# Inverse norms of queries and keys from the first phase, keys kept feature-major, and new borders of the scan

## What was changed

The sums of squares are made for five pairs of feature tiles instead of four, so for the keys too. Late in the first stage they are read back as one flat block, GpSimd makes all inverse roots, and they are stored. Attention loads keys feature-major straight into the window and one load repeats the inverse roots over the partitions; one VectorE instruction scales the window in place. Key rows are made only for the last two tiles, which are outputs. At the scan's start the first group of step 1 goes ahead of the last weight parts, and its loads are reordered; at its end the final states are copied and stored by ScalarE. The output projection makes the first weight in two halves, after the first half of the first rows.

```diff
-        Q_PAIRS, CONV_FIRST, CONV_PAIRS = 4, 6, 6
+        Q_PAIRS, CONV_FIRST, CONV_PAIRS = 5, 6, 6
...
+                if p == PASSES - 1 and i == 7:
+                    sp.wait_ge(sums_out, 64 * Q_PAIRS * PASSES)
+                    sp.dma_start(qk_flat, flat_rows(io.qk_sums)).then_inc(sums_back, 16)
                 if p == PASSES - 1 and i == 14:
+                    sp.wait_ge(qk_ready, 1)
+                    sp.dma_start(flat_rows(io.qk_rstd), qk_flat).then_inc(rstd_out, 16)
...
+            pool.wait_ge(sums_back, 16)
+            pool.tensor_scalar(qk_flat, qk_flat, 1.0 / HEAD, EPS, ALU.mult, ALU.add).then_inc(qk_means, 1)
+            pool.wait_ge(qk_means, 1)
+            pool.tensor_tensor(qk_flat, qk_flat, half[:, :].to_broadcast([P, FLAT]), ALU.pow).then_inc(qk_ready, 1)
...
+            def load_k(m, slot):
+                t = TokenTile(m)
+                after(sp, S["scores"], NKV * m - NKV)
+                after(sp, S["k_carried"], m - 1)
+                for h in range(2):
+                    sp.dma_start(k_win[slot][h * HEAD:(h + 1) * HEAD, :, CHUNK:CHUNK + t.n],
+                                 io.proj[T_K:T_K + 2, :, bass.ds(t.col, t.n)]
+                                 .rearrange("t (j d) n -> d (t j) n", d=HEAD)).then_inc(k_in[slot], 16)
+                sp.dma_start(k_rstd[slot][:, :, 0:t.n],
+                             io.qk_rstd[NH:NH + NKV, bass.ds(t.col, t.n)].partition_broadcast(P))\
+                    .then_inc(k_in[slot], 16)
...
-            def key_norms(m, slot):
-                pool.wait_ge(S["k_mean"], m + 1)
-                pool.tensor_tensor(k_stat[:, 2, :], k_stat[:, 1, :], half[:, 0:NKV], ALU.pow).then_inc(S["k_rstd"], 1)
...
-            def key_rows(m, slot):
-                act.wait_ge(S["kr_ready"], m + 1)
-                after(act, S["k_scaled_r"], m)
-                act.activation(k_rows[:, :, :], x2[:, 0:2 * P].rearrange("p (h d) -> p h d", d=HEAD), ACT.Copy)\
-                    .then_inc(S["k_copied"], 1)
-                after(act, S["k_summed"], m)
-                act.activation(k_sq[:, :, :], x2[:, 0:2 * P].rearrange("p (h d) -> p h d", d=HEAD), ACT.Square)\
-                    .then_inc(S["k_squared"], 1)
...
-            def key_window(m, slot):
-                t = TokenTile(m)
-                act.wait_ge(S["kd_ready"], m + 1)
-                after(act, S["scores"], NKV * (m - 1))
-                at_col = 0 if t.sample else CHUNK
-                act.activation(k_win[:, slot, :, at_col:at_col + P], x1[:, :].rearrange("p (g n) -> p g n", g=NKV),
-                               ACT.Copy).then_inc(S["k_win_ready"], 1)
...
-            def key_sums(m, slot):
-                dve.wait_ge(S["k_squared"], m + 1)
-                dve.tensor_reduce(k_stat[:, 0, :], k_sq[:, :, :], AX.X, ALU.add).then_inc(S["k_summed"], 1)
-                dve.wait_ge(S["k_summed"], m + 1)
-                after(dve, S["k_rstd"], m)
-                dve.tensor_scalar(k_stat[:, 1, :], k_stat[:, 0, :], 1.0 / HEAD, EPS, ALU.mult, ALU.add)\
-                    .then_inc(S["k_mean"], 1)
-
             def key_scale(m, slot):
-                t = TokenTile(m)
-                lo = CHUNK if t.sample else 0
-                dve.wait_ge(S["k_rstd"], m + 1)
-                dve.wait_ge(S["k_copied"], m + 1)
-                dve.tensor_tensor(k_scaled[lo:P, :, :], k_rows[lo:P, :, :], spread(k_stat[lo:P, 2, :], HEAD), ALU.mult)\
-                    .then_inc(S["k_scaled_r"], 1)
-                dve.wait_ge(S["k_scaled_r"], m + 1)
-                if t.sample:
-                    dve.wait_ge(S["stored_cache"], 16)
-                dve.tensor_tensor(k_norm[lo:P, :, :], k_scaled[lo:P, :, :],
-                                  kw[lo:P, :].unsqueeze(1).to_broadcast([P - lo, NKV, HEAD]), ALU.mult)\
-                    .then_inc(S["k_norm_r"], 1)
-                dve.wait_ge(S["k_norm_r"], m + 1)
-                if t.sample:
-                    dve.wait_ge(S["cache_k_in"], 32)
-                after(dve, S["kd_ready"], m)
-                dve.tensor_tensor(k_twice[:, :, :, :], k_norm[:, :, :].unsqueeze(2).to_broadcast([P, NKV, 2, HEAD]),
-                                  qw8.unsqueeze(1).unsqueeze(1).to_broadcast([P, NKV, 2, HEAD]), ALU.mult)\
-                    .then_inc(S["k_twice_r"], 1)
-
-            def query_means(m, slot):
-                t = TokenTile(m)
-                dve.wait_ge(S["ssq_ready"], m + 1)
+
+                t = TokenTile(m)
+                at = slice(CHUNK, CHUNK + t.n)
+                dve.wait_ge(k_in[slot], arrived(m, slot, 3))
+                if isinstance(m, int) and m >= TILES - 1:
+                    after(dve, S["ko_ready"], m - TILES + 1)
+                    dve.scalar_tensor_tensor(k_out[:, :, 0:t.n], k_win[slot][0:HEAD, :, at], kw[0:HEAD, :],
+                                             k_rstd[slot][0:HEAD, :, 0:t.n], ALU.mult, ALU.mult)\
+                        .then_inc(S["k_out_ready"], 1)
+                    dve.wait_ge(S["k_out_ready"], m - TILES + 2)
+                dve.scalar_tensor_tensor(k_win[slot][:, :, at], k_win[slot][:, :, at], kq,
+                                         k_rstd[slot][:, :, 0:t.n], ALU.mult, ALU.mult).then_inc(S["k_win_ready"], 1)
...
-            def keys_values(m, slot):
-
-                t = TokenTile(m)
-                pe.wait_ge(kv_in[slot], arrived(m, slot, 2))
-                after(pe, S["branch_ready"], 2 * (m - 3))
-                for i in range(2):
-                    mm = pe.transpose(x2[:, i * P:(i + 1) * P], k_raw[slot][:, i, :], ident)
-                mm.then_inc(S["kr_ready"], 1)
-                after(pe, S["k_win_ready"], m)
+            def values_turned(m, slot):
+
+                t = TokenTile(m)
+                pe.wait_ge(v_in[slot], arrived(m, slot))
+                after(pe, S["v_ready"], m)
+                if t.sample:
+                    pe.wait_ge(S["k_rows_ready"], 1)
                 for w in range(t.chunks):
                     for i in range(2):
                         mm = pe.transpose(x1[:, (2 * w + i) * P:(2 * w + i + 1) * P],
                                           v_raw[slot][:, i, w * CHUNK:w * CHUNK + P], ident)
                 mm.then_inc(S["vt_ready"], 1)
...
-            def keys_turned(m, slot):
-                pe.wait_ge(S["k_twice_r"], m + 1)
...
-                    mm = pe.transpose(x1[:, g * P:(g + 1) * P],
-                                      k_twice[:, g, :, :].rearrange("p a d -> p (a d)"), ident)
-                mm.then_inc(S["kd_ready"], 1)
...
             load_feat(1, 1)
-            load_acs(1)
-            for q in range(4, KT):
+            for q in range(4, RAWS):
                 load_w(q)
             load_g(0, 0)
+            load_acs(1)
+            load_w(RAWS)
+            load_feat(2, 0)
+            load_w(RAWS + 1)
             load_acs(2)
...
-                if not (isinstance(m, int) and m == TILES):
+                if has_prev(m, 2) and not (isinstance(m, int) and m == TILES):
                     load_feat(m + 1, 1 - slot)
...
+            act.wait_ge(S["yg_ready"], 2 * TILES + 2)
+            act.wait_ge(S["ylo_ready"], 2 * TILES + 2)
+            act.wait_ge(S["yhi_ready"], 2 * TILES + 2)
+            act.wait_ge(S["ysq_ready"], 2 * TILES + 2)
+            for i in range(4):
+                act.wait_ge(S["final_turned"], i + 1)
+                act.activation(final[:, i, :], (x_ps, y_ps)[i % 2][:, :], ACT.Copy).then_inc(S["final_copied"], 1)
+                act.wait_ge(S["final_copied"], i + 1)
+                act.dma_start(io.new_state[i // 2].rearrange("(k p) n -> p k n", p=P)[:, (i % 2) * 4:(i % 2) * 4 + 4, :],
+                              final[:, i, :].rearrange("p (k n) -> p k n", k=4)).then_inc(S["final_out"], 16)
...
                 square_sums(0)
+                first_group(1, 1)
                 for q in range(4, KT):
                     low_w(q)
...
-                inter(m, slot, 0)
-                update(m, 0)
-                skipped(m, slot, 0)
+                if has_prev(m, 2):
+                    first_group(m, slot)
...
-            for i in range(4):
-                dve.wait_ge(S["final_turned"], i + 1)
-                if i == 0:
-                    dve.wait_ge(S["ss_ready"], TILES + 1)
-                    dve.wait_ge(S["ylo_ready"], 2 * TILES + 2)
-                dve.tensor_copy(final[:, i, :], (x_ps, y_ps)[i % 2][:, :]).then_inc(S["final_copied"], 1)
-                if i == 1:
-                    gate_out(TILES, 0, 0)
+            gate_out(TILES, 0, 0)
...
-            high_w(0)
-            high(0)
+            high(0, (0,))
+            first_high_w(0)
+            first_high_w(1)
+            high(0, (1,))
...
-            low_w(0)
-            low(0)
+            low(0, (0,))
+            first_low_w(0)
+            first_low_w(1)
+            low(0, (1,))
...
+                        if t == 0 and right == W11:
+                            for part in range(2):
```

(148 more changed lines are left out.)

151 lines of the change are left out of this document (72 added, 79 removed).

## The program it belongs to

```python
def rmsnorm(x, w):
    y = xf * lax.rsqrt(jnp.mean(xf * xf, axis=-1, keepdims=True) + EPS)
    return (y * w.astype(jnp.float32)).astype(x.dtype)
...
    h = rmsnorm(x, norm_w)
    q, k, v, z_a, xbc, z_b, dt_raw, g_a, g_b = jnp.split(h @ w_in, split_points(SPLITS), axis=-1)
    q = rmsnorm(q.reshape(bsz, T, N_HEADS_A, HEAD_DIM), q_norm_w)
    k = rmsnorm(k.reshape(bsz, T, N_KV_A, HEAD_DIM), k_norm_w)
...
        attn = swa_prompt(q, k, v, rel_table, sinks)     # window: this chunk of 64 and the one before
...
    y, h_last = ssd_scan(xs, dt, a, bm, cm, h0)
    y = y + d_skip.astype(jnp.float32).reshape(N_GROUPS, HEADS_PER_GROUP, 1) * xs.astype(jnp.float32)
    y = y.reshape(bsz, T, D_SSD).astype(x.dtype) * jax.nn.silu(z_b)
    y = rmsnorm(...)
    o_a = (attn * jax.nn.silu(z_a)) @ w_o_attn
    o_b = y @ w_o_ssd
    merged = jax.nn.sigmoid(g_a) * o_a + jax.nn.sigmoid(g_b) * o_b
    x = x + (merged @ w_out).astype(x.dtype)
    return x, new_k, new_v, new_conv, h_last
```

## The kernel as it stood

| what | value |
|---|---|
| median of 3 runs | 2149.63 us |
| profiled execution | 2152.68 us (span 2151.0 us) |
| TensorE matmul (PE) busy | 2051.1 us, 95% |
| VectorE (DVE) busy | 1636.1 us, 76% |
| ScalarE (ACT) busy | 1177.5 us, 55% |
| GpSimd (POOL) busy | 468.8 us, 22% |
| matmul 128x352 of the first stage, L1076 into x_ps | x1008, mean 326 ns |

### Its profile

How to read it: one execution, slowest core, us unless ns; L and a number is a source line. 1 busy time by engine, 2 the same in 40 slices (tenths; PEclk the granted TensorE clock), 3 DMA queues, 4 the chain that set the end, 5 groups by cost and what they waited for, 6 DMA issues and landing times. The chain is left out here.

```text
span 2151.0 us, 38127 instructions
## 1 busy us (share of the span) xinstructions
PE 2051.1 (95%) x12867; PEld 1849.3 (86%) x12867; DVE 1636.1 (76%) x2894; ACT 1177.5 (55%) x2541; POOL 468.8 (22%) x490
## 2 busy tenths in 40 slices
PE   5999999999999999999999689999977999997999
PEld 4999999999999999999999667777756778875887
DVE  6778887797889679799976466666547888895774
ACT  6446665554666556466655456556556666643221
POOL 1000000000000000000000155555525777772000
PEclk8999999999999999999999789999998999999999
DMA  6344443334444334333455334444366575666442
GB/s 127 110 127 146 146 160 118 134 125 137 145 146 142 124 133 131 116 119 133 152 166 172 118 96 128 116 110 136 97 206 173 152 219 181 192 176 230 129 171 88
DMA packets 340158, 307.82 MB, mean 143 GB/s; under 512 B 72985, under 2 KB 300129, under 8 KB 340001
## 3 DMA queue, kind: packets, MB, share of 16 engines
q1 hardware_dynamic: 340017, 305.98, 46.0%
HBM read 216.22 MB, written 89.73 MB: 142 GB/s over the span
## 5 line engine op out<-in xcount | busy, mean ns | idle before, releaser
L1076 PE MATMUL x_ps<-hh,wh 128*128 128x352 f32 x1008 | 328.2, 326 | 7.2 <-DVE hl L832 5.5
L1078 PE MATMUL x_ps<-hh,wl 128*128 128x352 f32 x1008 | 324.7, 322 | 0.0
L1077 PE MATMUL x_ps<-hl,wh 128*128 128x352 f32 x1008 | 324.3, 322 | 0.0
L559 ACT ACTIVATE wh<-w_raw 128x512 fp32r<-128x512 f32 x336 | 210.4, 628 | 141.2 <-PE z_ps L1078 80.9
L808 DVE TENSOR_TENSOR wl<-ws,wh 128x512 fp32r<-128x512 f32 x252 | 171.4, 689 | 109.7 <-ACT wh L559 109.4
L808 DVE TENSOR_TENSOR wl<-w_raw,wh 128x512 fp32r<-128x512 f32 x336 | 229.6, 684 | 5.3 <-ACT wh L559 0.2
L588 ACT ACTIVATE arena<-x_ps 128x352 f32<-128x352 f32 x252 | 117.0, 464 | 205.7 <-PE x_ps L1078 205.5
L1076 PE MATMUL z_ps<-hh,wh 128*128 128x352 f32 x672 | 219.1, 326 | 1.3 <-DVE hl L832 1.3
L1078 PE MATMUL z_ps<-hh,wl 128*128 128x352 f32 x672 | 215.7, 321 | 0.0
L1077 PE MATMUL z_ps<-hl,wh 128*128 128x352 f32 x672 | 215.4, 321 | 0.0
L1076 PEld LDWEIGHTS x_ps<-hh,wh 128*128 128x128 f32 x1008 | 190.0, 188 | 16.0 <-issue 16.0
(11 more groups left out here) (301 smaller groups left out, 5347.3 us busy)
## 6 DMA issues: line engine op xcount, KB each, us to landing
w_raw<-in_w_in_dram SPq DMA_DIRECT2D x84, 1024.0 KB, 5.2
proj<-row SPq DMA_DIRECT2D x84, 704.0 KB, 3.4
arena<-acs_dram SPq DMA_DIRECT2D x16, 1024.0 KB, 8.2
arena<-proj SPq DMA_DIRECT2D x8, 1280.0 KB, 9.1
s_feat<-proj SPq DMA_DIRECT2D x8, 1280.0 KB, 9.8
a_z<-proj SPq DMA_DIRECT2D x16, 512.0 KB, 3.9
a_gate_t<-proj SPq DMA_DIRECT2D x16, 512.0 KB, 3.9
branch_rows<-a_branch SPq DMA_DIRECT2D x16, 512.0 KB, 2.7
```

The source lines that it names most:

```text
L559: act.activation(wh[:, j], left(n, j), ACT.Copy).then_inc(whi_ready, 1)
L1076: pe.matmul(out, wh[:, j, k], hh[:, j, k], start=first and k == 0, stop=False, skip_group_check=more)
L1077: pe.matmul(out, wh[:, j, k], hl[:, j, k], start=False, stop=False, skip_group_check=more)
L1078: mm = pe.matmul(out, wl[:, j, k], hh[:, j, k], start=False, stop=k == 3, skip_group_check=more)
```

## A guess before measuring

TensorE was taken to bound the kernel in attention; 11.6 + 7.3 + 2 + 5 + 5.5 - 6 = 25.4 us off 2149.6 gave 2124 us, and a higher granted clock 2121 us, range 2104 to 2137 us.

## Timing with the edit

New time over old: 0.9874, so faster.

The changed kernel takes 2123.28 us (median of 4 runs, 2122.87 to 2123.63) against 2149.4 us before (median of 4, 2148.79 to 2153.5). The ratio is 0.9874, with a 95% interval of 0.9859 to 0.9889: 26.1 us less. The profiled executions, 2152.68 us before and 2123.63 us after, differ by more, 29.1 us, since the one of before lies 3.3 us over the median of its runs.

What follows compares the result with a forecast made beforehand.

Steps and rivals of the forecast that it cites:

- TensorE bounds attention, so work taken off it there comes back as time: Middle of attention, TensorE busy 98.34 of 100 us: removing six key transposes per tile saves 0.68 us, 11.6 us in 17 tiles.
- The waits for keys go, and the first tile gets shorter: Attention: waits for doubled keys go, 7.3 us in all; the first tile's shorter chain gives an estimated 2 us more.
- The key work of the other engines gives nothing by itself: Attention: key work taken off VectorE, ScalarE and GpSimd, at 56 to 62 us of 100, gives only the waits it caused.
- The scan's start gives 5 us: Scan's start: the 5.0 us wait for the state goes, its first group no longer standing behind weight parts; counted as 5.
- The scan's end gives half of 10.8 us: Scan's end: 10.8 us before the first output product shrink by half, 5.5 us, through smaller first pieces and moved state copies.
- The fifth round of squares, added in each of three passes of the first stage, costs 6 us, at least 4: First stage: 12 added matmuls for key squares cost at least 4 us at 0.326 us each; 6 us taken.
- Less idle time raises the granted clock: Borders: less idle time may raise the granted clock there, pulling the likeliest time from 2124 to 2121 us.
- The side that would have made it slower, a late load of repeated roots: Attention: late load makes TensorE wait some 2.5 us in each of 17 tiles, 42 us, about 2166 us; slower: chance 0.04.

## Afterwards

### Why the prediction was right

The forecast was 2121 us (2104 to 2137); the kernel took 2123.28 us, 26.1 us less than before. The steps one by one:

- *TensorE bounds attention, so work taken off it there comes back as time.* It held. In the changed kernel a tile of attention takes 19.56 us where it took 20.48 us, and TensorE is busy for 98.75 of 100 us, as before. With six spare transposes a tile put back and nothing else, attention was 9.9 us longer in the trace and the kernel took 2131.28 us. The forecast had 11.6 us for this, from 0.68 us a tile. The put-back cost 0.44 us a tile: the changed kernel's TensorE has small waits for turned probabilities (3.1 us from 1253 to 1570 us), and the spare work filled them. At the stage's start it cost 2.9 us in little more than two tiles: the mean granted clock was 0.55 there, and four spare transposes took 1.05 us where four key transposes take 0.41 us at the full clock.
- *The waits for keys go, and the first tile gets shorter.* It held. Attention as a whole became 20.6 us shorter, where transposes, waits and the first tile had been put at 11.6 + 7.3 + 2 = 20.9 us. The **main cause of the measured outcome** is that keys reach the scores in attention without the round trip of transposes and waits: with only the first stage and attention changed the kernel took 2134.93 us against 2149.38 us. With spare work arranged in the old chain in the changed kernel all of the gain was lost (2152.92 us; more than the old chain cost, since attention was 9.2 us longer than before), while the same kinds of work without the chain cost 11 us (2134.52 us). By these runs about 10 of attention's 20.6 us are TensorE's own transposes. The other 10 or so are what is left over and are put down to waits, somewhat under half of them at the start of the stage, which went from 42.12 to 34.46 us. The waits that the trace named before, 3.4 us after the first output product, are less than that, since the view counts a wait from the modelled end of the matmul before it. The distance between starts shows more. From four transposes of probabilities to the next matmul it is 0.36 us where nothing is waited for, and 0.79 to 0.93 us ahead of the transposes of doubled keys (kernel before):

```profile
1341.72 0.60 PE L1830 MATMUL a_pt_ps<-arena,a_prob_n 128*128 128x128 f32 x4
1342.51 0.66 PE L1795 MATMUL a_x<-arena,a_k_twice 128*128 128x128 f32 x4 [0.20 <-DVE a_k_twice L1656]
...
1347.89 0.60 PE L1830 MATMUL a_pt_ps<-arena,a_prob_n 128*128 128x128 f32 x4
1348.25 0.48 PE L74 MATMUL a_o_ps<-a_w_hi,a_at_hi 128*128 128x512 f32 x1
...
1362.05 0.60 PE L1830 MATMUL a_pt_ps<-arena,a_prob_n 128*128 128x128 f32 x4
1362.98 0.65 PE L1795 MATMUL a_x<-arena,a_k_twice 128*128 128x128 f32 x4 [0.33 <-DVE a_k_twice L1656]
```

Over the 15 tiles after the first output product these waits come to 6.9 us by starts, twice the 3.4 us of the view. By starts a tile's balance nearly closes: 0.68 us of transposes and 0.50 us of wait are gone, about 0.20 us of wait for turned probabilities is new, and 0.92 us were gained.

- *The key work of the other engines gives nothing by itself.* Nearly right. With it put back alone the kernel took 2126.12 us, 2.8 us more; a tile took 19.58 us, so it is free in the middle of the stage, and 1.8 us of it is at the stage's start, where TensorE waits for those engines anyway.
- *The scan's start gives 5 us.* It gave 5.2 us (62.36 to 57.18 us), though not by one wait alone: the wait for the state fell from 5.0 to 0.8 us, a load wait of 2.1 us went, and a new wait of 4.3 us for a statistic appeared 7 us later.
- *The scan's end gives half of 10.8 us.* It gave 5.2 us; with both borders changed and nothing else, the kernel took 2141.88 us, 7.5 us less.
- *The fifth round of squares, added in each of three passes of the first stage, costs 6 us, at least 4.* This is the term that was mis-sized: the first stage became 2.45 us longer (1.4 to 3.9 us over all traces). The floor took the modelled duration of a 128x352 matmul, 326 ns, as its price. Such matmuls start every 0.16 us, and four of the added kind take 0.73 us from their start to the next, as the timeline of the changed kernel shows (start, duration):

```profile
911.34 0.80 PE L1119 MATMUL xt<-conv_acc,heads 128*32 128x352 f32 x8
912.07 0.43 PE L1104 MATMUL x_ps<-hh,wh 128*128 128x352 f32 x1
912.33 0.32 PE L1105 MATMUL x_ps<-hl,wh 128*128 128x352 f32 x1
```

Three rounds are 2.2 us, which fits the 2.45 us within that spread. The Trainium skill's Perfetto Trace Analysis, Identifying the Most-Contended Engine, says that matmul busy time is no good measure of how close a kernel is to its roofline, because pipelined matmuls look smaller in the trace. This trace agrees that busy time is not the price, but in it the matmuls look larger: 0.32 us of modelled duration at 0.16 us of distance. The Trainium skill's TensorEngine Tiling (Array Packing), Key Properties, says that independent tiles of the array can work in parallel. The four sums go to four groups of 32 columns, and their 0.73 us is in keeping with that, but no run here had them in the same columns, so it is not shown.

- *Less idle time raises the granted clock.* It was put at 3 us on top of the sum and is not borne out as a gain of its own: the mean granted clock went from 0.979 to 0.984, but behind the shorter wait TensorE still began the output projection at the lower of its two levels (1.2 GHz) and stayed there for 4.9 us where it had been 3.4 us, and that stage became 0.7 us longer. Without this step the forecast would have been 2124 us, nearer to what was measured.
- *The side that would have made it slower, a late load of repeated roots,* did not show: no wait of TensorE or VectorE in attention is for the key loads, at a DMA share of 0.53 where it was 0.41. The waits for keys that are left are 0.6 and 0.4 us, one in each of the first two tiles, for VectorE's scaling and copying.

That the forecast came within 2.3 us is in part luck. The stages of the two profiled executions add up to 29.1 us against the sum of 25.4 us, and what is missing there is about what the first stage was overpriced by; the medians differ by 26.1 us because the profiled execution before lies 3.3 us over its median.

What stays open: the two halves of the change, taken alone, give 14.5 and 7.5 us by the medians, the whole 26.1 us. By the spans of the traces they give 17.7 and 10.8 us, the whole 29.1 us. The missing 4.2 us of the medians are no more than the spread of the kernel before, 2147.74 to 2154.01 us, which enters the sum of the halves twice. And that the part of attention's gain beyond the transposes is all waits is argued from what is left over, since the spare chain cost more than the old one.

### What to carry to other kernels

On a full engine, price a removal by the distance between starts, not by durations, and add the waits that the removed chain held there, also by starts; in this stage they were worth about as much as the work itself. A norm that needs only sums along features can be finished where the data are made, and the consumer then scales in its own layout with no turn there and back. Work on engines at 60% was free in the middle of this stage (0.02 us a tile) and cost 1.8 us at its start, where everything stands behind one chain.

### What the hardware showed

The power of a 128x330 block on GpSimd took 53.43 us, 0.16 us per element of a partition, where one of 88x1 took 0.55 us. It ran at 934.64 us, far ahead of the attention stage that uses it at 1213.73 us:

```profile
933.56 1.00 POOL L572 TENSOR_SCALAR arena<-arena 128x330 f32<-128x330 f32 x1 [215.06 <-DMA arena<-qk_sums]
934.64 53.43 POOL L574 TENSOR_TENSOR arena<-arena,half 128x330 f32<-128x330 f32 x1
```

Placed at the start of attention, it would have stood on the path; that was not run.
